# State-space stage: kernel products on four column tiles, and the second output table made by GpSimd

### What does this kernel compute?

```python
lam_bar = jnp.exp(lam * dt)
b_bar = ((lam_bar - 1) / lam)[..., None] * b
bu = jnp.einsum('blgc,gpc->blgp', uf.astype(jnp.complex64), b_bar)
bu = bu.at[:, 0].add(lam_bar * x0)
...
_, xs = lax.associative_scan(combine, (a, bu), axis=1)
c = lax.complex(c_re.astype(f32), c_im.astype(f32))
y = jnp.real(jnp.einsum('blgp,gcp->blgc', xs, c))
y = y + d.astype(f32).reshape(S5_GROUPS, S5_CH_PER_GROUP) * uf
```

### What was edited?

The CS table (its two products and the subtraction, 128x1024 each) leaves VectorE's list and becomes a function of GpSimd with a temporary CSt of its own: the first quarter's table is made ahead of the loop, each later one after the second rotation add of the quarter before. The eight kernel products of a quarter write four strips of 32 partitions in one bank, four column tiles of the array, and ScalarE evicts them in four pieces of 16x256 in place of two of 16x512. TensorE waits for the new mark CS ahead of the output products.

```diff
-        CS2 = t4("CS", [P, 2, NG, LAGS, CH])
+        CS2, CSt = t4("CS", [P, 2, NG, LAGS, CH]), t4("CSt", [P, NG, LAGS, CH])
...
+                def turned_table(q):
+                    gs, CS = slice(q * NG, (q + 1) * NG), CS2[:, q % 2]
+                    shape = [P, NG, LAGS, CH]
+                    q1, q2 = (x[:, q, :].rearrange("p (g c) -> p g c", c=CH).unsqueeze(2).to_broadcast(shape) for x in (Q1, Q2))
+                    re, im = (LC[:, c, gs, 1:LAGS + 1].unsqueeze(3).to_broadcast(shape) for c in range(2))
+                    if q >= 2:
+                        pe.wait(g, f"y{q - 2}")
+                    pool.drain(g)
+                    pool.did(g.tensor_tensor(CS, re, q2, ALU.mult))
+                    pool.did(g.tensor_tensor(CSt[:, :, :, :], im, q1, ALU.mult))
+                    pool.drain(g)
+                    pool.did(g.tensor_tensor(CS, CS, CSt[:, :, :, :], ALU.subtract), f"CS{q}")
+
+                turned_table(0)
                 for q in range(4):
...
                         pool.did(g.tensor_tensor(zin[:, part], zin[:, part], z2[:, part], ALU.add), f"zin{q}_{bnk}")
+                    if q < 3:
+                        turned_table(q + 1)
...
                     for x in range(NG):
-                        mm = t.matmul(ps[4 + x // 4][0:CH, (x % 4) * P:(x % 4 + 1) * P], Bb[:, gs[x], :],
+                        j = 32 * (x % 4)
+                        mm = t.matmul(ps[4][j:j + CH, (x // 4) * P:(x // 4 + 1) * P], Bb[:, gs[x], :],
                                       CL[:, x, 0:LAGS, :].rearrange("p k c -> p (k c)"), start=True, stop=True)
...
                     act.wait(t, f"ada_row{q}")
                     dve.wait(t, f"zc{q}")
+                    pool.wait(t, f"CS{q}")
...
-                    for bnk in range(2):
-                        act.did(a.activation(Kt[:, 4 * bnk:4 * bnk + 4].rearrange("c g k n -> c (g k n)"), ps[4 + bnk][0:CH, :], ACT.Copy), f"Kt{q}")
+                    for j in range(4):
+                        act.did(a.activation(Kt[:, j::4].rearrange("c g k n -> c g (k n)"),
+                                             ps[4][32 * j:32 * j + CH, 0:2 * P].rearrange("c (g n) -> c g n", g=2), ACT.Copy), f"Kt{q}")
...
-                    table(CS, Wt[:, :, 0:LAGS, :], LC, q2, q1, LAGS, ALU.subtract, None, first=1)
```

More of the change, by code:

```diff
@@ L1610, in _ @@
                 pool.did(g.tensor_tensor(dd[:, :, :], bc(ident[0:CH, 0:CH], [CH, GROUPS, CH], 1), bc(D16[:, :], [CH, GROUPS, CH]), ALU.mult))
+                def turned_table(q):
[11 more added lines that the diff above has]
+                turned_table(0)
                 for q in range(4):
-                    gs, Es = slice(q * NG, (q + 1) * NG), Es2[:, q % 2]
+                    gs = slice(q * NG, (q + 1) * NG)
                     act.wait(g, f"Kt{q}")
@@ L1795, in tables, with table @@
                     gs = slice(q * NG, (q + 1) * NG)
-                    CL, CS = CL2[:, q % 2], CS2[:, q % 2]
-                    def table(dst, tmp, lam, x, y, n, op, name, first=0):
+                    CL = CL2[:, q % 2]
+                    def table(dst, tmp, lam, x, y, n, op, name):
                         shape = [P, NG, n, CH]
-                        lr_, li_ = (lam[:, c, gs, first:first + n].unsqueeze(3).to_broadcast(shape) for c in range(2))
+                        lr_, li_ = (lam[:, c, gs, 0:n].unsqueeze(3).to_broadcast(shape) for c in range(2))
                         tt(dst, lr_, x.unsqueeze(2).to_broadcast(shape), ALU.mult)
```

### What did one profiled run look like?

One profiled execution on the slowest core, in us unless ns is written; L12 is line 12 of the kernel. 1 busy time (PEld: TensorE's weight loads), 2 busy tenths in 40 slices (PEclk: granted clock), 3 DMA queues, 4 the chain that ended last, 5 costly groups with the idle time before them and its releaser, 6 DMA issues. The chain is left out here.

```text
span 1120.6 us, 15543 instructions
## 1 busy us (share of the span) xinstructions
PE 1028.5 (92%) x5452; PEld 607.5 (54%) x5452; DVE 579.5 (52%) x1295; ACT 355.7 (32%) x729; POOL 232.0 (21%) x370
## 2 busy tenths in 40 slices
PE   3899999899999889978999999999969999999995
PEld 3466666544587677766887445344443333333342
DVE  3253345777344765567894253446675333323348
ACT  6121222103411264342232343333212433333333
POOL 0100000058342244413111100002222121111360
PEclk9899999989999889797998899999959999999998
DMA  9685616201011430026771920022168767799684
GB/s 330 206 217 192 237 61 239 75 39 76 38 15 30 78 78 1 1 85 238 255 269 36 347 86 20 38 93 78 56 175 268 255 234 246 247 333 367 232 287 163
DMA packets 126995, 177.09 MB, mean 158 GB/s; under 512 B 37470, under 2 KB 81747, under 8 KB 126904
## 3 DMA queue, kind: packets, MB, share of 16 engines
q1 hardware_dynamic: 117510, 147.03, 39.1%
q0 software_dynamic: 6496, 18.96, 5.2%
q10 hardware_dynamic: 2906, 10.02, 2.2%
HBM read 129.06 MB, written 45.85 MB: 156 GB/s over the span
## 5 line engine op out<-in xcount | busy, mean ns | idle before, releaser
L371 PE MATMUL bank<-hw 128*128 128x344 f32 x576 | 170.8, 459 | 3.8 <-ACT hw L555 3.8
L371 PEld LDWEIGHTS bank<-hw 128*128 128x128 f32 x576 | 110.5, 193 | 62.5 <-issue 6.3
L2254 PE MATMUL bank<-hw,H 128*64 (+1 forms) x608 | 136.6, 602 | 2.1 <-ACT hw L2364 2.1
L456 PE MATMUL bank<-hw 128*128 128x512 f32 x256 | 115.6, 608 | 4.3 <-ACT qkvT L583 4.3
L2755 PE MATMUL bank<-hw 128*128 128x512 f32 x232 | 106.5, 602 | 0.5 <-DVE hw L1974 0.5
L2254 PEld LDWEIGHTS bank<-hw,H 128*64 128x64 f32 x608 | 44.1, 139 | 89.7 <-issue 89.7
L456 PEld LDWEIGHTS bank<-hw 128*128 128x128 f32 x256 | 64.5, 256 | 51.0 <-issue 32.6
L2272 PE MATMUL bank<-yy,H 128*64 128x512 f32 (+1 forms) x304 | 69.4, 598 | 2.1 <-ACT H L2343 2.1
L2364 ACT ACTIVATE hw<-hw 128x2048 f32 x19 | 36.3, 1911 | 108.7 <-PE bank L2254 95.2
L2755 PEld LDWEIGHTS bank<-hw 128*128 128x128 f32 x232 | 41.7, 190 | 44.1 <-issue 41.5
L2387 DVE COPY H<-bank 128x256 f32<-128x256 f32 x19 | 8.1, 424 | 110.3 <-PE bank L2237 110.3
(11 more groups left out here) (588 smaller groups left out, 1850.3 us busy)
## 6 DMA issues: line engine op xcount, KB each, us to landing
ys_d<-ZO SPq DMA_DIRECT2D x18, 1024.0 KB, 12.9
yy<-in_w_down SPq DMA_DIRECT2D x16, 1024.0 KB, 10.2
hw<-in_w_gate SPq DMA_DIRECT2D x16, 1024.0 KB, 7.1
hw<-in_w_up SPq DMA_DIRECT2D x16, 1024.0 KB, 10.4
ys_d<-H ACTq DMA_DIRECT2D x19, 512.0 KB, 6.7
hw<-in_w_in SPq DMA_DIRECT2D x4, 2048.0 KB, 8.1
yy<-in_w_ada SPq DMA_DIRECT2D x4, 2048.0 KB, 8.7
hw<-in_w_ada SPq DMA_DIRECT2D x8, 1024.0 KB, 12.1
```

The lines of the kernel that those rows point to most:

```text
L371: mm = t.matmul(ps[3 * (m % 2) + s][:, 0:SEG], w_ring[:, q % 2, k, (m % 4) * P:(m % 4 + 1) * P], hT[:, k, s * SEG:(s + 1) * SEG], start=(k ...
L456: mm = t.matmul(ps[b % 4][0:n, :], tok, w_ring[:, q % 2, k, :], start=(k == 0), stop=(k == KD - 1))
L2254: mm = t.matmul(ps[2 + p][lane, :], xT[p][:, k, lane], wgu[:, bass.ds(bufs[j], 1), k, :].rearrange("p o n -> p (o n)"), start=(k == 0), st ...
```

### How long did it take before?

| | |
|---|---|
| time, median of 3 runs | 1127.72 us |
| span of the profiled execution (its own time) | 1120.6 us |
| TensorE (PE) busy, whole span | 1028.5 us (92%) |
| VectorE (DVE) busy, whole span | 579.5 us (52%) |
| GpSimd (POOL) busy, whole span | 232.0 us (21%) |
| in the 106 us from 506 to 612 us: PE, DVE, ACT, POOL busy | 98.26, 83.80, 29.09, 19.59 us |

### What did the forecast say?

TensorE was taken to pace the state-space stage, VectorE close behind (98 and 84 of 106 us). Three quarters losing 2 to 3 us each, 6 to 9 us, less up to 1 us gain: middle +6.5, 1134 us, range 1126 to 1140.

### What happened to the run time?

Run time went up by 1.6%.

The changed kernel took 1142.10 us (median of 4 runs, 1140.79 to 1144.48), beside 1126.72 us for the kernel before in the same comparison. The ratio is 1.0159 with a 95% interval of 1.0132 to 1.0185: slower, by 15 to 21 us (the two medians lie 15.4 us apart). The profiled execution spans 1138.9 us, 18.3 us more than before.

What follows compares the result with a forecast made beforehand.

Steps and rivals of the forecast that it cites:

- scans were taken to run freely beside GpSimd: State-space stage, VectorE's scans: said not to suffer beside a GpSimd add, which took 1.36 us for 512 columns.
- 2.3 us of cover: Part of GpSimd's CS table that the scans were to cover, from near 552.1 us until Zc at 554.4 us.
- The slack: VectorE's CL table: about 2.5 us to spare, as its products can start 1.4 us later than 541.9 us.
- One price: CS table on GpSimd: about 2.6 us for each operation of 1024 columns, three about 7.9 us.
- the prediction's own sum: Table time left uncovered, 5.5 us, blocks Zc, Zs or the W and CL tables; a quarter loses 2 to 3 us.
- 0.5 us ahead of the output products: Ahead of the output products, which start at 557.26 us: half a microsecond to spare.
- The mutual exclusion: GpSimd's and VectorE's tensor_tensor seem to shut each other out: last CL pass 2.10 us, against 1.36 us otherwise.
- the 0.5 us expected: Kernel products on TensorE: sixteen passes shrink from 1.92 us to perhaps 0.5 us a quarter on four column tiles.
- the gain: Shorter kernel products: almost all becomes longer wait for ScalarE's eviction; at most 0.3 us a quarter comes through.
- What VectorE shed: Three CS operations leave VectorE, 3.7 us a quarter; this becomes wait for TensorE, on no path.

### Why was the prediction wrong?

It had the kind of cause, and missed the size: it expected 6.5 us of loss and an upper end of 1140 us; the kernel took 1142.1 us, 15 to 21 us slower than before. Of the direction it was hardly sure: it gave slower a chance of 0.49 and no change 0.43.

**The main cause.** A VectorE scan that meets a running GpSimd tensor_tensor ends only after it: 0.28 us after, in the two cases shown. Behind the rotation adds GpSimd now works 6.3 us on the table (1.93, 2.05 and 2.34 us), right beside the eight scans, and these take 9.2 us in place of 3.7 us. Zc and Zs follow the scans and the output products follow Zc, so TensorE stood idle for 17.3 us ahead of the output products of three quarters, where it had stood 1.2 us. With the second to fourth table moved to VectorE's idle time behind CL, all else as in the change, the scans took 3.67 us and the kernel 1125.65 us, the same as before (ratio 1.0013, 0.9994 to 1.0032). With the column tiles alone it was also the same (1.0015, 0.9989 to 1.0042); with the table on GpSimd alone it was 1148.57 us. With one of the table's three operations on GpSimd (1.93 us) the scans took 5.37 us and the kernel 1134.22 us.

**The step that failed: scans were taken to run freely beside GpSimd.** The prediction said that scans did not suffer beside a GpSimd add, and took 2.3 us of GpSimd's table as covered by the scans. That came from a row that merges eight scans into 3.68 us, in which nothing looks held up. The line's own least, median and most were 391, 393 and 1442 ns: in each quarter one scan was already stuck for the length of the second add. Read so, the kernel before priced the change: seven free scans and one stuck for as long as GpSimd works. The 2.3 us of cover were in truth delay.

**The slack was credited in the wrong place.** The prediction let the blocked time fall partly on the W and CL tables, where CL had about 2.5 us to spare, and so came to 2 to 3 us a quarter. In the trace all that the second to fourth table blocked was scans, ahead of Zc, where the slack was 0.4 us (in the second quarter VectorE's last work for the output products ended at 556.88 us, and they started at 557.26 us); in the first quarter there was none. GpSimd was done before VectorE reached W. The scans were 5.5 to 5.6 us longer, and TensorE's new wait was 6.0, 4.8 and 5.2 us. Of the 6.0 us, 1.3 us is gain of the column tiles: in the first quarter they made TensorE ready that much earlier, and it waited.

**A term was left out: the clock.** The output products of the second and third quarters ran at a granted clock of 0.71 and 0.69, where they had had 1.00, and took 7.58 and 7.86 us in place of 5.54 and 5.55 us; those of the fourth got 1.2 us back, so that the four quarters lost 3.1 us in sum. Waits of 16.0 us and these 3.1 us, less the first quarter's 1.3 us for shorter kernel products, make 17.8 of the 17.9 us by which the profiled stage grew. That the new idle time lowered the clock is not shown: with the table moved late the second quarter ran at 0.64 without such idle time, its four quarters took 27.7 us in sum against 26.6 us before, and the kernel's time was the same.

**One price was too high, and it hid part of the miss.** The table was put at 7.9 us, scaled from an add of 1.36 us for 512 columns. The three operations took 6.3 us. With that, the prediction's own sum, 6.3 us less 2.3 us of cover, 0.5 us ahead of the output products and 2.5 us of CL's slack, gives 1.0 us a quarter, 3 us in all. That its 6.5 us came nearer to the truth than this was luck: two errors with opposite signs.

**What held.** The mutual exclusion, read from one CL pass of 2.10 us beside a GpSimd instruction, was right: X0r, a small product on VectorE, took 2.15 us beside the table in place of 0.41 us. The column tiles did shorten the kernel products (0.63 us for 1.92 us, near the 0.5 us expected), and the gain did turn into wait: 1.64 us for ScalarE's eviction in place of 0.35 us. What VectorE shed was indeed on no path: with the table moved late, VectorE waited 5.25 us for TensorE ahead of a rotation, against 1.48 us with the tiles alone, and the time did not change.

The Trainium skill has the mechanism, on the page "SBUF — State Buffer", section "Who interferes with whom": "A DVE instruction with two SBUF inputs contends with a GpSimd instruction that reads SBUF". It calls the shared ports an exclusive lock, in which the order of issue decides who is blocked. The trace agrees: a scan stuck for 2.08 us behind a 2.05 us product, and a rotation that reads its first input from PSUM at 0.69 us beside a GpSimd add, as fast as without it.

### What carries over to other kernels?

Work that goes from VectorE to GpSimd is not off VectorE when it runs beside VectorE work that takes both inputs from SBUF, as the scans do: price it as VectorE time at nearly GpSimd's duration (0.88 of it here). It was free where VectorE waited, and a rotation that reads one input from PSUM was not held up. Here the same 6.3 us a quarter cost 15 to 21 us in all beside the scans of three quarters, and nothing measurable when each table was made later, behind VectorE's CL. Before saying that an operation does not suffer beside another, look at the longest single instruction of its group, not at a merged row: 1442 ns beside a median of 393 ns was the answer. And an engine's time that ends in a wait for another engine, as the kernel products here, can be cut to a third without a measurable effect.

### What did the hardware show?

- The exclusion reaches small instructions too: a copy of 8x128 elements on VectorE took 2.36 us beside GpSimd's subtraction in the first quarter, and 0.20 to 0.22 us elsewhere.
- The engines alternate by whole instructions: between GpSimd's back-to-back operations VectorE finished a stuck scan, and met the next operation with the scan behind it. GpSimd's times hardly grew beside them (1.93 and 2.05 us beside scans, 1.94 and 1.94 us with VectorE idle). But in the first quarter, where it met the last CL pass and X0r, its first product took 2.93 us: there GpSimd seems to have been held up in turn.
- GpSimd's products of two broadcast operands took 1.9 to 2.05 us for 1024 columns, the subtraction of two dense tables 2.34 us, less than twice the 1.36 us of its add of 512 columns.
- Sixteen passes of 128 columns on four column tiles took 0.63 us, a third of 1.92 us.
